# 4 MB pair loads of expert weights, a spacer chunk, GATE_F sums on GpSimd, and shifted PE fillers in a fused decoder layer

### What is the reference?

```python
mod = silu(c) @ w_ada + b_ada            # 6 parts: shift/scale/gate for mixer (a) and ffn (f)
h = rmsnorm(x, g_attn) * (1 + scale_a) + shift_a
proj = h @ w_in + b_in                   # 256 tokens, D = 1024, D_IN = 2304
x = x + gate_a * (heads(proj) @ w_out + b_out)      # 8 block-sparse heads, 8 windowed heads with sinks
h = rmsnorm(x, g_ffn) * (1 + scale_f) + shift_f
for e in range(32):                      # top 4 of 32 experts per token
    gu = h @ w_gate_up[e] + b_gate_up[e]
    g, u = minimum(gu[:, :1024], 7), clip(gu[:, 1024:], -7, 7)
    y = ((u + 1) * (g * sigmoid(1.702 * g))) @ w_down[e] + b_down[e]
    out = out + combine[:, e:e+1] * y
x = rmsnorm(x + gate_f * out, g_final)
```

### What was edited?

- A chunk `SPACER` (128 floats per half) takes ring slot 4 in the head, so that the experts begin at chunk 20 and not 19, an even number. It is given free by the last matmul of the fourth adaLN chunk.
- Passes two to seven load two neighbouring chunks in one transfer of 4 MB, 32 KB per partition in one run, into two neighbouring slots, once both are free. The weights are laid out in pairs in memory. TensorE waits once for each pair. Passes one and eight still load single chunks.
- The gate of the feed-forward part (`GATE_F`, chunks ADA 10 and 11): the two sums and the product with `b_down` move from VectorE to GpSimd, with a copy out of PSUM by ScalarE ahead of them; the two matmuls `gate_total` move into the first expert's gate products.
- The fillers: those inside `mod_strips` (4 and 8 matmuls ahead of the two halves, for the third and fourth chunk) go; 4 come ahead of the first strips, 4 ahead of the transposes of x, and the 4 behind the last strips become 8. (`keep_clock(n)` is 4n matmuls.)
- The residual x1 is added into the result banks in the last pass, one bank for each expert, and no longer in the first. In the last expert, `scatter((0,), True)` moves from the middle of the last chunk to behind it.

```diff
+SPACER = ("spacer", 0)
+HEAD_CHUNKS = ADA[0:4] + [SPACER, Q_M, ADA[4], K_M, ADA[5], V_M, ADA[6], ADA[7], Q_S, ADA[8], ADA[9], KV_S,
                           ("out", 0), ("out", CW), ADA[10], ADA[11]]
 PRE = len(HEAD_CHUNKS)
...
+        def wait_weights(eng, n, it, opening, closing):
+
+            if n % 2 == 0 or opening:
+                wait_half(eng, n, 0, it)
+            elif closing:
+                wait_half(eng, n, 0, 1)
...
+                    if (kind, first) == SPACER:
+                        sp.dma_start(ring[0:1, n % RING, hf * HT, 0:P], w_head[n, hf, 0:1, 0:P]
+                                     ).then_inc(half_in[n % RING][hf], 16)
+                        continue
...
-            def load_experts(it, p, closing=False):
+            def load_experts(it, p, closing=False, single=False):
                 for e in range(EPB):
                     for j in range(CPE):
                         n = PRE + CPE * e + j
+                        pair = bass.ds((p * EPB + e) * (CPE // 2) + j // 2, 1)
+                        if not (single or closing):
+                            if j % 2 == 0:
+                                sp.wait_ge(half_used, it * (2 * EPB * CPE) + (2 * (n + 1 - RING) + 2))
+                                sp.dma_start(ring[:, n % RING:n % RING + 2].rearrange("p r k n -> p (r k n)"),
+                                             w_experts[pair].rearrange("a p c n -> p (a c n)")
+                                             ).then_inc(half_in[n % RING][0], 16)
+                            continue
                         sp.wait_ge(half_used, it * (2 * EPB * CPE) + (2 * (n - RING) + 2))
                         if closing and e == EPB - 1 and j >= 4:
 
                             for hf in range(2):
                                 sp.dma_start(ring[:, n % RING, hf * HT:(hf + 1) * HT].rearrange("p k n -> p (k n)"),
-                                             w_experts[bass.ds((p * EPB + e) * CPE + j, 1), :,
-                                                       hf * HT * CW:(hf + 1) * HT * CW].rearrange("a p n -> p (a n)")
+                                             w_experts[pair, :, j % 2, hf * HT * CW:(hf + 1) * HT * CW].rearrange("a p n -> p (a n)")
                                              ).then_inc(half_in[n % RING][hf], 16)
                             continue
                         sp.dma_start(ring[:, n % RING].rearrange("p k n -> p (k n)"),
-                                     w_experts[bass.ds((p * EPB + e) * CPE + j, 1)].rearrange("a p n -> p (a n)")
+                                     w_experts[pair, :, j % 2].rearrange("a p n -> p (a n)")
                                      ).then_inc(half_in[n % RING][0], 16)
 
-            all_rounds(sp, load_experts)
+            load_experts(0, 0, single=True)
+            all_rounds(sp, load_experts, begin=1)
...
+            pool.wait_ge(same_in, 16 * 6)
+            for i in (10, 11):
+                pool.wait_ge(gate_copied, i - 9)
+                g = gates[:, 1, (i % 2) * CW:(i % 2 + 1) * CW]
+                pool.tensor_tensor(g, gate_strips[i % 2], g, ALU.add).then_inc(ada_taken, 1)
+            pool.wait_ge(ada_taken, 4)
+            pool.wait_ge(bdown_in, 16)
+            pool.tensor_tensor(bdown_sb, bdown_sb, gates[0:NE, 1, :], ALU.mult).then_inc(bdown_ready, 1)
...
+                a.wait_ge(mod_sums, i - 5)
+                a.activation(gate_strips[i % 2], gate_bank[i][:, :], ACT.Copy).then_inc(gate_copied, 1)
             a.wait_ge(comb_turned, 1)
             a.activation(combT, U[0:NE, 0:S], ACT.Copy).then_inc(combT_ready, 1)
...
+                    v.wait_ge(ada_taken, 4)
...
-            for i in (10, 11):
-                v.wait_ge(mod_sums, i - 5)
-                g = gates[:, 1, (i % 2) * CW:(i % 2 + 1) * CW]
-                v.tensor_tensor(g, gate_bank[i][:, :], g, ALU.add).then_inc(ada_taken, 1)
             v.wait_ge(routed, 1)
-            v.wait_ge(ada_taken, 4)
-            v.wait_ge(bdown_in, 16)
-            v.tensor_tensor(bdown_sb, bdown_sb, gates[0:NE, 1, :], ALU.mult).then_inc(bdown_ready, 1)
             all_rounds(v, experts)
...
-                        if i >= 2:
-                            keep_clock(2 if k else 1, bank[7])
                         wait_half(pe, n, k // HT)
                     j = k % HT
+                    if (i, k) == (3, KT - 1):
+                        wait_chunk(pe, chunk_no(SPACER))
                     last = pe.matmul(strip_bank[i % 2][32 * j:32 * j + 32, :], sc_wide[:, k, :], ring[:, n % RING, k, :],
                                      start=(k < HT), stop=(k >= HT))
                     if j == HT - 1:
-                        last.then_inc(half_used, 1)
+                        last.then_inc(half_used, 3 if (i, k) == (3, KT - 1) else 1)
...
+            pe.wait_ge(consts, 5)
+            keep_clock(1, bank[6])
             mod_strips(0)
-            pe.wait_ge(consts, 5)
             pe.wait_ge(line_copied, 1)
+            keep_clock(1, bank[7])
...
-            keep_clock(1, bank[7])
-            n = 4
+            keep_clock(2, bank[7])
+            n = chunk_no(Q_M)
...
-            def products(e, it, g, banks, second_half):
+            def products(e, it, g, banks, second_half, opening, closing):
 
                 odd = e % 2
                 for c in range(2):
                     n = PRE + CPE * e + 2 * g + c
                     to = banks[c]
                     for k in range(KT):
-                        if k % HT == 0:
-                            wait_half(pe, n, k // HT, it)
+                        if k == 0:
+                            wait_weights(pe, n, it, opening, closing)
                         if c == 0 and k == HT and second_half is not None:
                             pe.wait_ge(*second_half)
+                        if opening and e == 0 and g == 0 and c == 1 and k == HT:
+                            gate_total(10)
+                            gate_total(11)
...
-                        pe.matmul(total[t][c][:, :], ident[:, :], x_rows[:, t, cols], start=False, stop=False)
+
+            def add_x1(t, c):
+
+                cols = slice(c * CW, (c + 1) * CW)
+                pe.matmul(total[t][c][:, :], ident[:, :], x_rows[:, t, cols], start=False, stop=False)
...
-                        gate_total(10)
-                        gate_total(11)
+                    if closing:
+                        add_x1(*divmod(e, 2))
...
-                            if ending and c == 1 and k == HT:
-                                pe.wait_ge(y_first, it * EPB + EPB)
-                                pe.wait_ge(gT_ready, it * 2 + 2)
-                                scatter((0,), True)
...
+            pe.wait_ge(y_first, bodies * EPB)
+            pe.wait_ge(gT_ready, bodies * 2)
+            scatter((0,), True)
             pe.wait_ge(y_ready, bodies * EPB)
             scatter((1,), True)
```

More of the change, by code:

```diff
@@ L55 @@
 Q_M, K_M, V_M, Q_S, KV_S = [("in", CW * i) for i in range(5)]
-HEAD_CHUNKS = ADA[0:4] + [Q_M, ADA[4], K_M, ADA[5], V_M, ADA[6], ADA[7], Q_S, ADA[8], ADA[9], KV_S,
+SPACER = ("spacer", 0)
+HEAD_CHUNKS = ADA[0:4] + [SPACER, Q_M, ADA[4], K_M, ADA[5], V_M, ADA[6], ADA[7], Q_S, ADA[8], ADA[9], KV_S,
                           ("out", 0), ("out", CW), ADA[10], ADA[11]]
@@ L199, in build @@
         mod_ready, ada_rows, ada_taken = sem("mod_ready"), sem("ada_rows"), sem("ada_taken")
-        gate_strips_taken = sem("gate_strips_taken")
+        gate_strips_taken, gate_copied = sem("gate_strips_taken"), sem("gate_copied")
         strips_taken, mod_sums = sem("strips_taken"), sem("mod_sums")
@@ L1296, in experts @@
                     second_half = (xT_act, 1) if opening and e == 0 else (xT_ready, half_of_xT + 1)
-                    products(e, it, 0, (G, G), None if odd else second_half)
+                    products(e, it, 0, (G, G), None if odd else second_half, opening, closing)
                     if opening and e == 0:
@@ L1322, in experts @@
                         pe.wait_ge(xT_ready, half_of_xT + 3)
-                    products(e, it, 1, (U, Y), None)
+                    products(e, it, 1, (U, Y), None, opening, closing)
                     pe.wait_ge(actT_ready, it * (2 * EPB) + (2 * e + 1))
@@ L1329, in experts @@
                         for k in range(KT):
[L1330 to L1335, removed]
+                            if ending and k == HT:
+                                pe.wait_ge(half_in[n % RING][1], 16 * ((PRE - 1 - n % RING) // RING + 2))
+                            if k == 0:
+                                wait_weights(pe, n, it, opening, closing)
                             if c == 0 and k == 3:
@@ L1389 @@
     head = {"ada": blocks(np.asarray(w_ada)[0]), "in": blocks(w_q[:, :4 * CW]), "out": blocks(w_o)}
-    w_head = np.stack([head[kind][first // CW] if (kind, first) != KV_S else np.zeros((2, P, HT * CW), np.float32)
```

(3 more changed lines are left out.)

### What does the profiler show before the change?

One profiled execution on the slowest core, in us unless ns is written; L12 is line 12 of the kernel. 1 busy time (PEld: TensorE's weight loads), 2 busy tenths in 40 slices (PEclk: granted clock), 3 DMA queues, 4 the chain that ended last, 5 costly groups with the idle time before them and its releaser, 6 DMA issues.

```text
span 1109.5 us, 19579 instructions
## 1 busy us (share of the span) xinstructions
PE 1030.0 (93%) x8228; PEld 681.6 (61%) x8228; DVE 336.1 (30%) x941; ACT 117.8 (11%) x279; POOL 1.4 (0%) x12
## 2 busy tenths in 40 slices
PE   5999998999999999998989898977999998989897
PEld 2768545667666666665656565644666665656564
DVE  1564835313131313131313131310313221313132
ACT  2112632000100010001000000000000000000002
POOL 0000000000000000000000000000000000000000
PEclk9999999999999999999999999997999999999999
DMA  9999839999999999999999999999999999999994
GB/s 375 401 422 396 353 114 376 425 427 387 426 427 427 427 429 428 428 429 429 428 429 429 428 429 429 428 424 425 428 427 426 429 428 428 429 426 426 428 425 170
DMA packets 39835, 450.61 MB, mean 406 GB/s; under 512 B 5558, under 2 KB 8296, under 8 KB 10344
## 3 DMA queue, kind: packets, MB, share of 16 engines
q1 hardware_dynamic: 38672, 447.56, 95.9%
q10 hardware_dynamic: 1112, 2.31, 0.6%
HBM read 448.39 MB, written 1.47 MB: 405 GB/s over the span
## 4 chain that ended last, share of the span: by engine, by line
PE 61%; DMA 35%; DVE 2%; issue 2%; ACT 0%; SPq 0%; DVEq 0%
DMA ring<-w_experts 34%; PE bank L1265 24%; PE bank L1348 13%; PE bank L1230 5%; PE bank L987 4%; PE bank L1107 2%; PE bank L1221 2%; PE bank L1242 1%; PE bank L1036 1%; DMA ring<-w_head 1%; PE bank L941 1%; PE bank L1261 1%; PE bank L928 1%; PE bank L1316 1%; PE bank L1050 0%
## 5 line engine op out<-in xcount | busy, mean ns | idle before, releaser
L1265 PE MATMUL bank<-ring,late 128*64 128x256 f32 x4096 | 483.2, 383 | 43.4 <-DMA ring<-w_experts 28.3
L1265 PEld LDWEIGHTS bank<-ring,late 128*64 128x64 f32 x4096 | 289.3, 137 | 192.4 <-issue 38.6
L1348 PE MATMUL bank<-ring,late 128*64 128x256 f32 x2048 | 240.2, 383 | 9.4 <-DMA ring<-w_experts 9.4
L1348 PEld LDWEIGHTS bank<-ring,late 128*64 128x64 f32 x2048 | 142.9, 137 | 93.3 <-issue 16.1
L822 DVE TENSOR_TENSOR late<-bank,gates 64x256 f32<-64x256 f32 x128 | 54.0, 422 | 166.3 <-PE bank L1348 165.4
L842 DVE TENSOR_SCALAR late<-bank 128x256 f32<-128x256 f32 x64 | 27.2, 425 | 236.0 <-PE bank L1265 236.0
L835 DVE TENSOR_SCALAR late<-bank 128x512 f32<-128x512 f32 x32 | 22.1, 691 | 217.8 <-PE bank L1265 217.8
L514 ACT ACTIVATE late<-late 128x512 f32<-128x512 f32 x32 | 20.1, 630 | 520.3 <-DVE late L835 520.3
L1221 PEld LDWEIGHTS bank<-late,x_rows 128*128 128x128 f32 x544 | 62.0, 192 | 7.0 <-issue 6.2
L1221 PE MATMUL bank<-late,x_rows 128*128 128x128 f32 x544 | 65.3, 278 | 0.0
L1230 PE MATMUL bank<-late 128*128 128x256 f32 x256 | 59.7, 386 | 1.0 <-DVE late L822 1.0
(11 more groups left out here) (178 smaller groups left out, 435.5 us busy)
## 6 DMA issues: line engine op xcount, KB each, us to landing
ring<-w_experts SPq DMA_DIRECT2D x190, 2048.0 KB, 32.2
ring<-w_head SPq DMA_DIRECT2D x36, 1024.0 KB, 19.9
ring<-w_experts SPq DMA_DIRECT2D x4, 1024.0 KB, 32.9
late<-bias_lines SPq DMA_DIRECT2D x1, 2048.0 KB, 33.8
x_rows<-x SPq DMA_DIRECT2D x2, 512.0 KB, 4.7
gates<-b_ada_row SPq DMA_DIRECT2D x2, 512.0 KB, 20.2
ring<-w_kv SPq DMA_DIRECT2D x2, 512.0 KB, 17.1
out<-late SPq DMA_DIRECT2D x4, 256.0 KB, 2.1
```

What stands on the lines that cost most here:

```text
L1265: last = pe.matmul(to[half * SLOTS:(half + 1) * SLOTS, c * QW:(c + 1) * QW], xT_e[:, e // 2 % 2, k, odd * SLOTS:(odd + 1) * SLOTS], ring[: ...
L1348: last = pe.matmul(to[rows * SLOTS:(rows + 1) * SLOTS, :], actT[:, blk * P + part * SLOTS:blk * P + (part + 1) * SLOTS], ring[:, n % RING, ...
```

### How fast was the old version?

| | before |
|---|---|
| time, median of 3 | 1108.42 us |
| the profiled execution: its own time, its span | 1111.27 us, 1109.5 us |
| TensorE busy | 1030.0 us (93%) |
| VectorE, ScalarE, GpSimd busy | 336.1, 117.8, 1.4 us |
| moved by DMA | 450.61 MB, mean 406 GB/s |
| chain that ended last | PE 61%, DMA 35%, DVE 2%, issue 2% |

### What was expected?

The weight stream was taken to set the time from 230 to 1050 us. The terms gave 1108.4 - 4 - 1.5 - 3 - 0.5 = 1099.4 us; the forecast was 1099.5 us, range 1089 to 1106.5 us.

### Did it help?

The edit saved 1.1% of the run time.

The changed kernel takes 1096.03 us (median of 4 runs, 1095.49 to 1098.58) against 1108.56 us (4 runs) before: a ratio of 0.9891, 95% interval 0.9877 to 0.9905, or 12.5 us less. The range of 1089 to 1106.5 us holds it.

A forecast was written before the change was run, and what follows sets the result against it.

The forecast's parts named there:

- What bounds the end: Weight stream, 230 to 1050 us: sets the time, so the end follows its restart after the hole (139 to 166 us).
- The head: Fillers between the third and fourth strips, 5.96 us, go; two added blocks cost about 1 us each; attention about 4 us sooner.
- The opening: TensorE's 2.79 us wait for a VectorE cut behind the gate sums, 2.6 us of stream lost; 1.5 us counted back.
- The x1 additions: Adding x1 in the last pass: hidden or worth half a microsecond, with the final scatter.
- The last scatter: Final scatter at the kernel's end: hidden or worth half a microsecond, with the x1 additions.
- The rate: Expert weight stream: 32 KB per partition would save 15 us if all were packet cost; 3 us counted.
- The way to the other side: Clock falls in the strips, first projection at half speed, late pairs empty the queue: near 1113 us; slower given 0.08.

The follow-up runs named there:

- another kernel with the same head: Against the changed kernel, only the spacer and the pair loads kept, the rest as before the change; 1104.59 us, ratio 0.9956.
- the changed kernel's second profile: The changed kernel with nothing edited, measured again beside two other kernels; 1094.81 us, ratio 0.9866.

### Why was the prediction right, and where a step missed?

The kernel became 12.5 us faster (1096.03 against 1108.56 us; 14.4 us when it was measured again, 1094.81 against 1109.17 us). The forecast was 9 us. The main cause has two parts, and one run splits them: with only the spacer and the pair loads kept, and everything else put back, the kernel took 1104.59 us. So the pair loads, with their longer runs in memory, give 4.6 us (against 1109.17 us), and the shorter and shifted work of TensorE and VectorE gives 9.8 us (1104.59 to 1094.81 us). The split from the other side agrees: with single loads and all the rest of the change the kernel was 10.9 us under the one before (1100.04 against 1110.93 us).

**What bounds the end.** The prediction said that the weight stream sets the time, and that the end comes as soon as the stream restarts after its hole. The first half holds: from 300 us on the stream runs unbroken, at 431 GB/s. The second half is the step that missed its mark. After the hole the stream catches up with the ring of 8 slots again and again, as its dips show, and until about 280 us it is TensorE, busy without a break, that gives out slots. Whatever shortens or advances its work in the head and the first expert pass counts as long as such dips follow. The two profiles taken beside each other, of the changed kernel and of the one with only the pair loads kept, show where. They reach the first gather of tokens together (167.36 and 167.06 us). From 180 to 200 us the stream moved 309 and 398 GB/s with only the pair loads and 399 and 387 in the changed kernel, 1.8 us of stream; from 240 to 280 us it moved 374 to 388 GB/s against 405 to 444, 4.3 us. By 300 us the changed kernel had moved 115.5 MB and the other 112.8 MB: at 427 GB/s, 6.3 us of lead.

**The head, 4 us forecast.** The fillers between the strips took 5.96 us on the chain, and the first projection started 8.9 us sooner in one profile (32.67 against 41.58 us). But 4.2 of these 8.9 us are 16 transposes, 8 sums and 16 strips that took 9.0 us in the profile before and 4.8 us in a profile of another kernel with the same head, which started the projection at 37.24 us. Fillers can also pay here: the 16 transposes ahead of the second strips took 1.97 us in all six profiles with the 8 new fillers ahead of them, and 3.65, 3.65 and 1.94 us in the three without; the prediction counted these fillers as a cost alone. At the first gather 5.3 us were left, because TensorE then waited 2.02 us for the last w_in chunk, which landed near 95 us, and found the clock at 0.50 behind the wait. Over all profiles the first gather came at 171.40, 169.45 and 167.06 us with the old fillers and at 164.00 to 167.36 us in the six with the new ones, 3.2 us sooner in the mean, with as much spread between executions. With the old fillers put back alone, the time did not rise clear of the noise (ratio 0.9898, interval 0.9860 to 0.9935, against 0.9891 and 0.9866). So the 4 us are neither shown nor excluded.

**The opening, 1.5 us forecast.** The mechanism is there: the wait of 2.79 us for VectorE's cut fell to 0.47 us, and came back with a dip to 314 GB/s when the gate sums were put back on VectorE. From 180 to 200 us that dip is worth 1.8 us of stream against the changed kernel's second profile (314 and 395 against 399 and 387 GB/s). By 300 us that kernel had moved 114.9 MB, the changed one 114.6 and 115.5 MB, and its time (ratio 0.9895) is not told apart. So the size fits, and the time does not confirm it.

**The x1 additions, called hidden.** This step failed. The four matmuls that add x1 take 4.2 us in a stretch in which TensorE sets the pace. Put back alone they cost 2.2 us by the medians (1097.02 against 1094.81 us, of intervals that overlap), and from 240 to 280 us the stream lacked 4.3 us against 427 GB/s. It lacked as much in the one other kernel with pair loads that has them there, and 0 to 0.5 us in the three profiles with pair loads in which neither they nor a fallen clock held TensorE up. So the trace shows the mechanism, and the price in time is 2.2 us, not clear of the noise. In the last pass they are hidden: TensorE still waits 0.99 and 1.11 us for weights at 1027 and 1032 us in the changed kernel, between the second and the third of them.

**Whether the parts add up.** The fillers, the gate sums and x1 were each put back alone; all of them together, with the last scatter, cost 9.8 us. Against the changed kernel's second ratio (0.9866) the fillers cost 3.6 us and the gate sums 3.2 us, x1 cost 2.2 us beside it, and the last scatter is worth 1.2 us (next paragraph): 10.2 us, so that they would add up. Against its first ratio (0.9891) the same three cost 0.8, 0.4 and nothing. The two ratios of one kernel differ by as much as a part is worth, so single restorations cannot say whether one part makes good what another loses.

**The last scatter.** From the landing of the last weights to the end took 13.1 us before (1096.42 to 1109.5 us) and 11.9 us after (1082.55 to 1094.4 us), since VectorE's last product now runs beside the scatter of the first columns. With the old order and the pair loads it was 13.1 us again (1087.39 to 1100.5 us). So 1.2 us, where the prediction counted 0.5 for this and x1 together: that term was too small. The waits that mark the landing, in the timelines before and after:

```profile
1096.42 1.59 PEld L1230 LDWEIGHTS bank<-late 128*128 128x128 f32 x8 [0.39 <-DMA ring<-w_experts]
```

```profile
1082.55 1.95 PE L1375 MATMUL bank<-ring,late 128*64 128x256 f32 x16 [0.50 <-DMA ring<-w_experts]
```

**The rate, 3 us forecast.** It was measured at 4.6 us with the pair loads alone. From 300 to 900 us the rate is 431 GB/s in every kernel with runs of 32 KB but one profile at 430, and 428 in the three with runs of 16 KB: before, with single loads, and with 4 MB transfers of two 16 KB runs. That last one shows that the number of transfers does not matter. Over the 302 MB, 428 to 431 GB/s is 706 - 701 = 5 us. A packet of 16 KB on one of 16 engines takes 16384 x 16 / 428 = 612.5 ns and one of 32 KB 1216.4 ns by the same sum, so one packet less would save about 9 ns, an estimate from these two rates (6 to 11 ns, as each is known to 0.5 GB/s). The Trainium skill, page "DMA: Bandwidth & Descriptors", section "Why small descriptors are slow (HBM only)", tells of a fixed cost per packet, and the trace agrees in kind.

The same page of the Trainium skill, section "Where 436 GB/s comes from", puts the ceiling of the 16 ports at 435.2 GB/s. The 428 and 431 GB/s here lie 1.7% and 1.0% under it, so little is left to win from the stream's rate.

**The way to the other side.** A fallen clock without fillers did come, in some executions. In the changed kernel's second profile the clock was at 0.59 from 30 to 40 us, and the first projection started at 36.96 us, 4.3 us later than in the first profile; but it took 14.64 us there against 14.01, not twice as long. It did not cost the gain: that measurement had the smaller ratio of the two. Pairs that are freed late did not take it back either, since the pair loads alone were 4.6 us faster.

### What carries over to other kernels?

In a kernel bound by a weight stream, look for the last moment at which the ring was full: until then the consumer's work counts, behind it only the rate, and neither the chain nor the stream's mean shows this moment by itself. The dips of GB/s in windows of 10 us do. Several shortcuts ahead of that moment, each worth as little as the spread between two measurements, are judged better by putting all back at once than one by one, with the changed kernel measured beside them. Once a stream is unbroken, longer runs per partition still give a little (0.7% from 16 to 32 KB), while larger transfers of the same runs give nothing.

### What did the runs show of the hardware?

- Runs of 32 KB are moved at 431 GB/s (430 in one of six profiles) and runs of 16 KB at 428 (three of three), and a run of either length is one packet (29470 packets against 38686).
- TensorE's granted clock falls to 0.50 (1.2 GHz) for short stretches at places that differ between executions of nearly the same work, also where TensorE shows no idle time. In the first profile of the changed kernel it was 0.66 from 230 to 240 us, with TensorE busy for all of it (0.50 from 233 to 239 us); in the second it was 1.00 there:

```profile
230.00:240.00 10.00, 10.00 (x25) 6.35 (x24) 0.78 (x2) 0.63 (x1) 0.00 (x0) 0.66 1.01 425
```

```profile
230.00:240.00 10.00, 10.00 (x50) 6.18 (x48) 1.38 (x2) 1.23 (x2) 0.00 (x0) 1.00 1.01 427
```

The 8 matmuls of L1310 and the 16 of L1257 took 4.08 and 6.67 us in the first and 3.69 and 3.72 us in the second, 3.3 us less. What makes it fall there stays open; no run here was made for it.
